# The last pair of experts of a mixture-of-experts layer written outside its loop, with the output rows built in PSUM

## What was changed

The loop runs one pair fewer and the last pair stands behind it as straight code. In that pair nothing is gathered for a next one. `xT` is multiplied by the identity into six PSUM banks (`turn_x`) during the last expert: three banks beside its first layer, three beside its second. The gate matrix is turned beside the first layer too. The last scatter multiplies `put` by `y_e` with rows of x as output, six matmuls of up to 128 x 512, and accumulates onto those banks, from which the rows are copied out. The bias of layer 2 is loaded into the first 32 rows of `y_e` and the gates into `put`, so that the scatter of the first pair, which before added zeros, adds the bias. The store of the output is divided otherwise between ScalarE and VectorE.

```diff
+    OB = [(B[5], B[6], B[7]), (B[0], B[1], B[2])]
...
-        pool.dma_start(b2_nat[0:N_EXP, :], A["b_mlp2"][0]).then_inc(sem("b2_landed"), 16)
+        pool.wait_ge(*at("moe_ready", 1))
+        pool.dma_start(y_e[0:N_EXP, :], A["b_mlp2"][0]).then_inc(sem("b2_landed"), 16)
...
     @block.tensor
+        with pe.Fori(0, n_loop) as pair:
+            ...
+        pair = n_loop
+        pe.wait_ge(*at("xg", pair * 2 + 2))
+        first_layer(pair, 0)
+        pe.wait_ge(*at("put", pair))
+        pe.wait_ge(*at("y_evac", pair * 4))
+        scatter(pair, range(0, 4))
+        turn_hidden(pair, 0)
+        scatter(pair, range(4, 7))
+        second_layer(pair, 0, range(0, 2))
+        scatter(pair, [7])
+        second_layer(pair, 0, range(2, 4))
+        pe.wait_ge(*at("y_evac", pair * 4 + 2))
+
+        def turn_x(c, half):
+            a, n = TOK[c]
+            for i in range(4):
+                mm(OB[half][c][0:n, P * i:P * i + P], xT[:, 4 * half + i, a:a + n], ident, start=(i == 0), stop=False)
+
+        def beside_first(k):
+            if k == 0:
+                pe.wait_ge(*at("acc_done", pair * 8 + 8))
+            if k < 3:
+                turn_x(k, 0)
+            if k == 4:
+                pe.wait_ge(*at("gpicks", pair + 1))
+                for c, (a, n) in enumerate(TOK):
+                    ins = tr(TB[1][:, a:a + n], gpick[0:n, c, :])
+                ins.then_inc(sem("put_ps"), 1)
+
+        first_layer(pair, 1, beside_first)
+        pe.wait_ge(*at("put", pair + 1))
+        turn_hidden(pair, 1)
+        turn_x(0, 1)
+        turn_x(1, 1)
+        second_layer(pair, 1, range(0, 2))
+        turn_x(2, 1)
+        second_layer(pair, 1, range(2, 4))
+        for half in range(2):
+            pe.wait_ge(*at("y_evac" if half == 0 else "y_last", pair * 4 + 3 if half == 0 else 1))
+            for c, (a, n) in enumerate(TOK):
+                mm(OB[half][c][0:n, :], put[:, a:a + n], y_e[:, 512 * half:512 * half + 512], start=False).then_inc(sem("y_ps"), 1)
-        pe.wait_ge(*at("put", n_pairs))
-        pe.wait_ge(*at("b2_landed", 16))
-        for d in range(KD + 2):
-            if d >= 2:
-                pe.wait_ge(*at("last_add", d - 1))
-            if d < KD:
-                mm(B[6 + d % 2][:, 0:T], b2_nat[0:32, P * d:P * d + P], gateT[0:32, :], stop=False)
-                if d == 0:
-                    pe.wait_ge(*at("y_evac", n_pairs * 4))
-                mm(B[6 + d % 2][:, 0:T], y_e[:, P * d:P * d + P], put, start=False).then_inc(sem("scat_ps"), 1)
-
-            k = d - 2
-            for c, (a, n) in enumerate(TOK if k >= 0 else ()):
-                ins = tr(B[2 * c + k // 4][0:n, P * (k % 4):P * (k % 4) + P], xT[:, k, a:a + n])
-                if k % 4 == 3:
-                    ins.then_inc(sem("y_ps"), 1)
...
     @block.scalar
-        fn(gateT[0:32, :], B[0][0:32, 0:T], ACT.Copy).then_inc(sem("gateT"), 1)
+        fn(put[0:32, :], B[0][0:32, 0:T], ACT.Copy).then_inc(sem("gateT"), 1)
...
+        pair = n_loop
+        fn(stat[:, 101:102], eps_col, ACT.Sigmoid)
+        glu_evac(pair, 0)
+        gate_half(pair, 0, 0)
+        gate_half(pair, 0, 1)
+        out_rows(pair, 0)
+        put_evac(pair, B[3])
+        glu_evac(pair, 1)
+        gate_half(pair, 1, 0)
+        gate_half(pair, 1, 1)
+        out_rows(pair, 1, [0])
+        for half in range(2):
+            act.wait_ge(*at("y_ps", 3 * half + 1))
+            fn(y_out[:, 0, 512 * half:512 * half + 512], OB[half][0][:, :], ACT.Copy).then_inc(sem("y_act"), 1)
+            if half == 1:
+                act.wait_ge(*at("y_ps", 6))
+                fn(y_out[0:NB, 2, 512:1024], OB[1][2][0:NB, :], ACT.Copy).then_inc(sem("y_act"), 1)
...
     @block.vector
-        for d in range(KD):
-            dve.wait_ge(*at("scat_ps", n_pairs * 8 + (d + 1)))
-            v.tensor_tensor(xT[:, d, :], xT[:, d, :], B[6 + d % 2][:, 0:T], ALU.add).then_inc(sem("last_add"), 1)
+        pair = n_loop
+        own_e = [expert_of(pair * 2 + u) for u in range(2)]
+        first_expert(pair, own_e[0])
+        gated_picks(pair, own_e)
+        lin_evac(pair, 1)
+        activate(pair, 1, 0, b1_of(own_e[1]))
+        activate(pair, 1, 1, b1_of(own_e[1]))
+        dve.wait_ge(*at("mm2", pair * 8 + 8))
+        v.tensor_copy(y_e[64:128, 512:1024], B[4][64:128, :]).then_inc(sem("y_last"), 1)
+        for half in range(2):
+            dve.wait_ge(*at("y_ps", 3 * half + 2))
+            v.tensor_copy(y_out[:, 1, 512 * half:512 * half + 512], OB[half][1][:, :]).then_inc(sem("y_dve"), 1)
+            if half == 0:
+                dve.wait_ge(*at("y_ps", 3))
+                v.tensor_copy(y_out[0:NB, 2, 0:512], OB[0][2][0:NB, :]).then_inc(sem("y_dve"), 1)
```

More of the change, by code:

```diff
@@ L486, in _ @@
         sp.wait_ge(*at("items_ready", 1))
-        n_pairs = sp.value_load(item_count[0:1, 0:1], min_val=N_EXP // 2, max_val=(N_EXP + EXTRA) // 2)
-        with sp.If(n_pairs > N_EXP // 2):
-            with sp.Fori(N_EXP, n_pairs * 2) as item:
+        n_loop = sp.value_load(item_count[0:1, 0:1], min_val=N_EXP // 2 - 1, max_val=(N_EXP + EXTRA) // 2 - 1)
+        with sp.If(n_loop > N_EXP // 2 - 1):
+            with sp.Fori(N_EXP, n_loop * 2 + 2) as item:
                 e = sp.value_load(item_expert[0:1, bass.ds(item, 1)], min_val=0, max_val=N_EXP - 1)
@@ L493, in _ @@
         y_p = O["y_p"][0].rearrange("(c p) d -> p c d", p=P)
+        sp.wait_ge(*at("y_act", 1))
+        sp.wait_ge(*at("y_dve", 1))
+        sp.dma_start(y_p[:, :, 0:512], y_out[:, 0:2, 0:512]).then_inc(sem("y_stored"), 16)
         sp.wait_ge(*at("y_act", 2))
-        sp.dma_start(y_p[:, :, 0:512], y_out[:, 0:2, 0:512]).then_inc(sem("y_stored"), 16)
-        sp.wait_ge(*at("y_act", 4))
-        sp.wait_ge(*at("y_dve", 1))
+        sp.wait_ge(*at("y_dve", 3))
         sp.dma_start(y_p[:, :, 512:1024], y_out[:, 0:2, 512:1024]).then_inc(sem("y_stored"), 16)
-        sp.wait_ge(*at("y_dve", 2))
+        sp.wait_ge(*at("y_act", 3))
         sp.dma_start(O["y_s"].rearrange("b l d -> (b l) d"), y_out[0:NB, 2, :]).then_inc(sem("y_stored"), 16)
@@ L1104, in _ @@
         pe.wait_ge(*at("b1_done", 1))
+        pe.wait_ge(*at("b2_landed", 16))
         pe.wait_ge(*at("items_ready", 1))
-        n_pairs = pe.value_load(item_count[0:1, 0:1], min_val=N_EXP // 2, max_val=(N_EXP + EXTRA) // 2)
+        n_loop = pe.value_load(item_count[0:1, 0:1], min_val=N_EXP // 2 - 1, max_val=(N_EXP + EXTRA) // 2 - 1)
         H, TB, YB, SB = B[0:2], B[2:4], B[4], B[5:8]
[L1109 to L1151, removed]
@@ new lines, in first_layer @@
+        def first_layer(pair, u, between=None):
+            for k in range(KD):
+                s = expert_slot(k)
+                pe.wait_ge(landed[s], (pair * 2 + (u + 1)) * 16 + landed_pre[s])
+                w = ring[:, s, :].rearrange("p (g j r n) -> p g r j n", g=2, r=2, n=P)
+                for g in range(2):
+                    for r in range(2):
+                        ins = mm(grid(H[g][64 * r:64 * r + 64, :], P), xg[:, k, BLK * u:BLK * u + BLK], w[:, g, r, :, :],
+                                 start=(k == 0), stop=(k == KD - 1))
+                    if k == KD - 1 and g == 0:
+                        ins.then_inc(sem("h_ps"), 1)
+                ins.then_inc(sem("mm1"), 1)
+                if between is not None:
+                    between(k)
@@ new lines, in turn_hidden, with second_layer @@
+        def turn_hidden(pair, u):
+            for half in range(2):
+                for g in range(2):
+                    if half == 0:
+                        pe.wait_ge(*at(("h_act", "h_dve")[g], pair * 2 + (u + 1)))
+                    for jj in range(2):
+                        j = 2 * half + jj
+                        ins = tr(TB[half][:, 256 * g + P * jj:256 * g + P * jj + P], h_sb[:, 512 * g + P * j:512 * g + P * j + P])
+                ins.then_inc(sem("hT_ps"), 1)
+        def second_layer(pair, u, js):
+            for j in js:
+                if j % 2 == 0:
+                    pe.wait_ge(*at("act", pair * 4 + (2 * u + j // 2 + 1)))
+                s = expert_slot(8 + j)
+                pe.wait_ge(landed[s], (pair * 2 + (u + 1)) * 16 + landed_pre[s])
+                for k in range(2):
+                    for r in range(2):
+                        ins = mm(YB[64 * r:64 * r + 64, :], act_e[:, BLK * (2 * j + k):BLK * (2 * j + k) + BLK],
+                                 ring[:, s, D * k + 512 * r:D * k + 512 * r + 512], start=(j == 0 and k == 0),
+                                 stop=(j == 3 and k == 1))
+                ins.then_inc(sem("mm2"), 1)
@@ L1153, in _, with scatter @@
+        def scatter(pair, ds):
+            for d in ds:
+                if d >= 3:
+                    pe.wait_ge(*at("acc_done", pair * 8 + (d - 2)))
+                mm(SB[d % 3][:, 0:T], y_e[:, P * d:P * d + P], put).then_inc(sem("scat_ps"), 1)
+        with pe.Fori(0, n_loop) as pair:
             pe.wait_ge(*at("xg", pair * 2 + 2))
-            first_layer(0)
+            first_layer(pair, 0)
```

(156 more changed lines are left out.)

3 lines of the change are left out of this document (removed).

## The computation

```python
logits = x2 @ w_router + b_router            # x2: 264 x 1024
top_val, top_idx = lax.top_k(logits, 4)
gate = softmax(top_val)
# for each block of tokens of one expert e:
hmid = x2[tok] @ w_mlp1[e] + b_mlp1[e]       # 1024 -> 2048
glu = minimum(hmid[:, :1024], 7.0)
lin = clip(hmid[:, 1024:], -7.0, 7.0)
act = glu * sigmoid(1.702 * glu) * (lin + 1.0)
y = act @ w_mlp2[e] + b_mlp2[e]              # 1024 -> 1024
out[tok] += y * gate
x = x + out
```

## The kernel as it stood

| what | value |
| --- | --- |
| median of 3 runs | 1491.81 us |
| the profiled execution, its own time | 1492.4 us |
| its span in the profile | 1490.6 us |
| PE (TensorE) busy | 1414.2 us, 95% |
| PEld (weight loads of TensorE) busy | 796.1 us, 53% |
| DVE (VectorE) busy | 446.8 us, 30% |
| ACT (ScalarE) busy | 273.9 us, 18% |
| HBM read and written, mean | 312 GB/s |
| chain of waits: matmuls at line 609 | 65% |
| chain of waits: weight transfers into the ring | 15% |

### One profiled run, no edit

One profiled execution on the slowest core, in us unless ns is written; L12 is line 12 of the kernel. 1 busy time (PEld: TensorE's weight loads), 2 busy tenths in 40 slices (PEclk: granted clock), 3 DMA queues, 4 the chain that ended last, 5 costly groups with the idle time before them and its releaser, 6 DMA issues.

```text
span 1490.6 us, 19104 instructions
## 1 busy us (share of the span) xinstructions
PE 1414.2 (95%) x6811; PEld 796.1 (53%) x6811; DVE 446.8 (30%) x1173; ACT 273.9 (18%) x538; POOL 24.4 (2%) x54
## 2 busy tenths in 40 slices
PE   8999989999999999999999999999999999999998
PEld 6887777887477544434434434344344343443444
DVE  3035342533751223122221321231213212222132
ACT  3323631221302101101111111011110110111111
POOL 3000000000000000000000000000000000000000
PEclk9999988998899699999999999999999999999996
DMA  8754222013396299999999999999999999999990
GB/s 271 221 170 141 90 64 82 29 58 119 113 328 218 106 419 392 417 417 419 418 417 416 419 418 418 416 418 418 419 416 418 419 418 416 417 418 419 417 416 33
DMA packets 119359, 464.34 MB, mean 312 GB/s; under 512 B 7555, under 2 KB 43501, under 8 KB 86512
## 3 DMA queue, kind: packets, MB, share of 16 engines
q1 hardware_dynamic: 117632, 458.29, 77.6%
q0 software_dynamic: 1520, 5.40, 1.4%
q10 hardware_dynamic: 176, 0.22, 0.0%
HBM read 459.09 MB, written 5.83 MB: 312 GB/s over the span
## 4 chain that ended last, share of the span: by engine, by line
PE 70%; DMA 16%; SPq 7%; DVE 3%; ACT 2%; issue 2%; DVEq 0%; ACTq 0%
PE bank L609 65%; DMA ring<-in_w_mlp 15%; SPq L481 7%; PE bank L613 4%; ACT arena L1470 0%; DVE arena L1950 0%; DMA arena<-in_x_prompt 0%; ACT arena L1345 0%; ACT arena L1208 0%; ACT ring L1230 0%; ACT arena L1344 0%; DVE arena L1959 0%; DVE arena L1956 0%; DVE arena L1697 0%; DVE arena L1952 0%
## 5 line engine op out<-in xcount | busy, mean ns | idle before, releaser
L609 PE MATMUL bank<-ring,arena 128*64 128x512 f32 (+2 forms) x3232 | 712.0, 588 | 41.5 <-ACT arena L1470 22.2
L609 PEld LDWEIGHTS bank<-ring,arena 128*64 128x64 f32 (+2 forms) x3232 | 240.7, 139 | 481.8 <-issue 426.6
L609 PE MATMUL bank<-arena 128*128 128x128 f32 (+8 forms) x1768 | 361.5, 343 | 15.0 <-DVE arena L1799 1.9
L609 PEld LDWEIGHTS bank<-arena 128*128 128x128 f32 (+5 forms) x1768 | 259.3, 196 | 124.1 <-issue 48.2
L609 PE MATMUL bank<-arena,ring 128*128 128x264 f32 (+2 forms) x1200 | 280.5, 390 | 4.5 <-DVE arena L1776 2.0
L609 PEld LDWEIGHTS bank<-arena,ring 128*128 128x128 f32 x1200 | 227.5, 200 | 51.0 <-issue 11.3
L1938 DVE COPY arena<-bank 128x512 f32<-128x512 f32 x32 | 22.1, 692 | 525.4 <-PE bank L609 525.4
L613 PE MATMUL bank<-arena 128*128 128x128 f32 (+6 forms) x603 | 93.4, 291 | 10.9 <-DMA arena<-in_x_prompt 5.7
L613 PEld LDWEIGHTS bank<-arena 128*128 128x128 f32 (+6 forms) x603 | 71.3, 147 | 32.4 <-issue 17.3
L1470 ACT ACTIVATE arena<-bank 64x512 f32<-64x512 f32 x64 | 37.8, 591 | 197.5 <-PE bank L609 196.7
L1950 DVE TENSOR_TENSOR arena<-bank,arena 128x512 f32<-128x512 f32 x64 | 44.0, 688 | 70.1 <-PE bank L613 67.7
(11 more groups left out here) (314 smaller groups left out, 452.2 us busy)
## 6 DMA issues: line engine op xcount, KB each, us to landing
ring<-in_w_mlp SPq DMA_DIRECT2D x384, 1024.0 KB, 19.7
ring<-in_w_in SPq DMA_DIRECT2D x25, 1024.0 KB, 5.3
ring<-in_w_branch SPq DMA_DIRECT2D x6, 1024.0 KB, 6.4
ring<-in_w_mem_kv SPq DMA_DIRECT2D x4, 1024.0 KB, 15.8
ring<-in_cache_mem_k SPq DMA_DIRECT2D x4, 1024.0 KB, 5.3
ring<-in_cache_mem_v SPq DMA_DIRECT2D x4, 1024.0 KB, 6.6
ring<-in_w_out SPq DMA_DIRECT2D x4, 1024.0 KB, 9.0
out_gdn_s<-arena POOLq DMA_DIRECT2D x2, 1024.0 KB, 7.9
```

What stands on the lines that cost most here:

```text
L609: return nc.tensor.matmul(out, lhsT, rhs, start=start, stop=stop, skip_group_check=True)
```

## On the chip

The kernel now needs 1.2% less time.

The changed kernel took 1469.74 us (median of 4 runs, 1463.78 to 1478.25) against 1492.17 us (4 runs) before: ratio 0.9882, 95% interval 0.9835 to 0.993. In a second session it was 1474.94 us (6 runs) against 1491.9 (11 runs): ratio 0.9887, interval 0.9841 to 0.9934. They say 1.2 and 1.1% faster, some 17 us by the ratio, and by the intervals anything from 10 to 25 us. The medians themselves lie 22.4 and 17.0 us apart. Whether the change is worth more or less than 1% these intervals do not decide.

A forecast was written before the change was run, and what follows sets the result against it. Weights bound the kernel up to the end of the last expert's first layer, then TensorE's order. Gains of 1.5 us (last expert) and 16 (drain), together 17.5, less 1.5 for leaving the loop, gave 1475.5 us, 8 in 10 between 1467 and 1484.

The forecast's parts named there:

- The drain: Behind the last expert's second layer: copy, six products, copy and issue take about 7.2 us instead of 23.2, gaining 16.
- the half clock: In the drain of before: most of its 23.2 us ran at a granted clock of 0.50, where it had been 1.00.
- The clock in the new drain: Behind the last expert's second layer: if the granted clock halves there as before, 5 us are lost again.
- The last expert: From its first layer to its second layer's end: no gathers, end near 1462.8 instead of 1464.3 us, gaining 1.5.
- the products beside it: Beside the last expert's first layer: twelve products turning x and the turn of the gates, about 4.4 us in all.
- 10.64/6: Last expert's first layer: time per weight slot, given as 1.75 us; eight slots would end near 1445.8 us.
- the price of a product that turns x: In the last expert: 0.36 us for each product of 128 columns, from twelve gather products that took 4.29 us.
- the twelve behind the first layer: Between the turn of the hidden rows and the second layer of the last expert: twelve products turning x, about 3.9 us.
- 1.5 us taken off for code that runs for the first time behind the loop: At the loop's end: three engines run new code while the DMA engines are saturated, taking 1.5 us off the gain.
- The rival: At the loop's end: code waits behind queued weights, 25.44 us, kernel near 1500 us; slower by over 1% had chance 0.04.

The follow-up runs named there:

- all eleven traces: Profiled executions: four of the kernel before (stretch 50.4 to 58.7 us), two of the changed kernel (40.0 each), five of kernels altered for one experiment each (41.2 to 47.8).
- two variants of the changed kernel: Changed kernel with the gather's 24 products put back, stretch 47.8 us; changed kernel with all 24 products turning x behind the last second layer, 43.1 us.

## Looking back

### Why the prediction was right, and where it was not

The main cause of the gain is that TensorE's work left the end of the kernel, where nothing hid it. Over half of it was the eight products of the layer-2 bias: with that part of the change alone, the stretch from the last expert's first layer to the end of the kernel fell from 50.4 us to 44.9 at the same full clock. With the gathers out as well it fell to 41.2, and with the last scatter as six products onto x in PSUM to 40.0. The last 1.2 us do not show that building the rows in PSUM pays by itself, since 1.5 us of the 41.2 were a second layer at a lower clock behind an idle gap of TensorE, and in the changed kernel the products that turn x fill that gap. In two of four traces the drain of before, all that runs behind the last expert's second layer, also ran at half clock, and the stretch took 8.0 or 8.3 us more; that of the changed kernel did in neither of its two.

**The drain, forecast at 7.2 us and 16 less than before.** From the end of the second layer to the last store's issue the changed kernel took 1459.21 - 1452.06 = 7.2 us. That it is the very number is luck: the six products took 5.81 us and not 5.3, and the 0.5 for an issue was not there, since the issue follows the last copy at once. The gain is mis-sized: 23.2 us of before came from one trace at half clock. In a second trace, with the clock at 1.00, the same drain took 14.8 us (1458.89 to 1473.69), so that the gain there is 7.6:

```profile
1451.80 7.09 PE L609 MATMUL bank<-ring,arena 128*64 128x512 f32 x32
...
1473.69 0.36 SPq L500 DMA_DIRECT2D out_y_s<-arena  x1
```

The forecast named the half clock but took it for fixed.

**The clock in the new drain, for which 5 us of risk were named.** It was 1.00 in both traces.

**The last expert, forecast 1.5 us shorter.** It was 2.4 shorter: from its start to the end of its second layer 30.0 us instead of 32.4. Its first layer did turn from waiting for weights to being bound by TensorE, and it ended 18.2 us from its start, as forecast, through two errors that offset each other: the products beside it took 3.7 us instead of 4.4, and the eight 1 MB slots of weights 14.6 instead of 14.0 (10.64/6 is 1.77 us a slot and not 1.75, and here it was 1.82). The step that was mis-sized is the price of a product that turns x, taken as 0.36 us from the gathers. Eight of them took 1.95 us, 0.24 each, because all use 128 rows, while in the gathers every third product uses 8 rows, and each such group of three took 0.39 us more than three full ones. So the twelve behind the first layer took 3.1 us and not 3.9. With the gathers' products put back the stretch grew by 7.8 us, so the part of the sum that took them off TensorE's path holds.

**1.5 us taken off for code that runs for the first time behind the loop.** It cost nothing. In the chain of waits of the changed kernel, and of the kernel before, the second layer of the last pair but one starts here:

```profile
1387.25 22.73 PE bank L610 x104
```

```profile
1397.08 8.76 PE bank L609 x40
```

From there to the last expert's start it is 34.8 us in both (1422.04 and 1431.88), and in all the other traces, with and without the loop's end in between. The rival, that this code comes behind the queued weights and costs 25 us, falls with it.

**The time, forecast at 1475.5.** It was 1469.74, then 1474.94. It agrees better than its terms, and that is luck in part: the drain's gain was counted with the half clock, which only some executions have, and the profiled pair got another 9.8 us ahead of the last expert, for which the forecast had no term. Nearly all of those were there before the expert loop. Its first copy on VectorE came (the line gives first and last start) at 518.2 us in the changed kernel and at 527.5 in the kernel before:

```profile
L1938 DVE COPY arena<-bank x32: 691/692/693, 527.5 to 1447.5; 128x512 f32<-128x512 f32 x32
```

```profile
L1981 DVE COPY arena<-bank x32: 691/691/693, 518.2 to 1440.3; 128x512 f32<-128x512 f32 x32
```

Whether this is chance is open. From that copy to the last expert it is 902.5 to 904.4 us in all eleven traces. The copy itself came at 523.9 to 528.4 in the four traces of before, at 518.2 and 520.3 in two of the changed kernel, at 518.0 to 521.2 in two variants of the changed kernel and at 527.8 in the third (the one with the drain of before), although all five run the same code up to there. So chance alone can move it by 9 us; that four of the five came earlier than every trace of before leaves room for a share of the change, whose altered load of the bias and copy of the gates also stand ahead of the loop. The kernel before with these two alone came at 532.4, which speaks against them as the source. The granted clock ahead of the loop differs between executions too (0.87 before and 0.97 after between 200 and 300 us), but the second trace of the changed kernel had 0.93 there, as had the second of before, and still came 3.6 us earlier.

### What to carry to other kernels

Where an engine works alone at the end, count its instructions before its waits: the cheapest part of this change, a bias moved to a product that had multiplied zeros, brought the largest share. Before you take a mean from a merged row, ask whether all its products have one shape. Price a stage at a granted clock of 0.50 only after a second trace of the same kernel has shown the same clock, and measure an effect of ten microseconds from an event just ahead of it instead of by the whole span. Work that has to be done anyway is best put where TensorE would sit idle: here it hid its own time, and the clock stayed up for what followed.

### What the runs showed of the hardware

- The clock in the drain of before. TensorE went from 1.00 to 0.50 (2.4 to 1.2 GHz) about 4 us behind the end of the second layer and stayed there, in two of four executions of one kernel, although its only wait in those 4 us was 0.67 us long. Seven traces of kernels without products of 32 rows in the drain all kept 1.00, which speaks for these products having a part in it; that is argued, since those drains are also shorter or lie otherwise in time.
- The clock behind an idle time. Both times that TensorE waited 1.92 us between the turn of the hidden rows and the second layer, the clock fell to 0.50 and that layer took 8.62 and 8.75 us instead of 7.1. In the three traces in which the turn of x filled that wait it stayed at 1.00.
- A product of 32 rows between products of 128 rows costs more than one of 128: 0.84 against 0.45 us on top of a step of 0.77. The Trainium skill, "TensorEngine Tiling (Array Packing)", section Key Properties, says that changing the tiling mode, not just the tile, drains TensorE. The steps of 1.61 and 1.22 us agree with it, but no run here shows the drain itself. "TensorE: Matmul & The Clock Gate", section Why this matters for your kernels, of the same skill has a single product of 32 rows take as long as one of 128; between products of 128 rows this was measured otherwise here.
- The same holds for products of 8 rows. In the gathers the starts are 0.11 us apart between instructions of full rows and 0.20 to 0.21 ahead of the two instructions that follow each change of rows, also for the full-row product behind it; a pair of changes cost 0.39 us there and 0.39 in the step of the drain (1.61 - 1.22). A product of 128 x 128 among its like took 0.22 to 0.24 us, whether or not it accumulates onto the columns of the one before.
- A change of the columns in use costs as well: in the six products of the last scatter, whose third and sixth are 8 columns wide, the starts of two instructions are 0.43 us apart, but 0.52 at each change of width, which is part of why the six took 5.81 us.
